# Splitting the heads' weight units on GpSimd by four half-width instructions in place of two full-width ones

## The diff under test

The units of the heads go through a new function. It takes each of the two steps (high part, low part) in two instructions, one for columns 0 to 511 and one for 512 to 1023. The semaphores are raised by the second instruction of each pair, as often as before. All other units (the output projections, the feed-forward network, the first two GLA units and the GLA rank unit) keep the old function.

```diff
+            def split_halves(unit, slot, count, skipped):
+
+                half = UNIT // 2
+                pool.wait_ge(slot_in[slot], count)
+                nc.gpsimd.tensor_tensor(ring_hi[slot][:, 0:half], ring_raw[slot][:, 0:half],
+                                        ones[:, :].to_broadcast([P, half]), ALU.mult)
+                nc.gpsimd.tensor_tensor(ring_hi[slot][:, half:UNIT], ring_raw[slot][:, half:UNIT],
+                                        ones[:, :].to_broadcast([P, half]), ALU.mult).then_inc(unit_hi, 1)
+                pool.wait_ge(unit_hi, unit + (1 - skipped))
+                nc.gpsimd.tensor_tensor(ring_lo[slot][:, 0:half], ring_raw[slot][:, 0:half],
+                                        ring_hi[slot][:, 0:half].bitcast(F32), ALU.subtract)
+                nc.gpsimd.tensor_tensor(ring_lo[slot][:, half:UNIT], ring_raw[slot][:, half:UNIT],
+                                        ring_hi[slot][:, half:UNIT].bitcast(F32), ALU.subtract).then_inc(unit_split, 1)
+
...
             def head_units(K, i, s0=0):
                 for s in range(s0, K["units"]):
-                    split(i * K["units"] + (K["unit0"] + s), s, slot_count(K["n"], i, s), skipped=(0 if K["n"] == "h" else 4))
+                    split_halves(i * K["units"] + (K["unit0"] + s), s, slot_count(K["n"], i, s), (0 if K["n"] == "h" else 4))
```

## The program it belongs to

```python
def chunked_gated_linear_attention(q, k, v, logf, s0, chunk):
    # per token: S_t = diag(exp(logf_t)) S_{t-1} + k_t v_t^T,  o_t = S_t^T q_t
    ...

def hgrn2_mixer(x, s0, lb, w_in, w_out, norm_g, chunk):
    proj = x @ w_in                      # q, fz, i, g: the weight units of the heads
    q, fz, i, g = jnp.split(proj, ...)
    ...
    o, s_new = chunked_gated_linear_attention(q, k, v, logf, s0, chunk)
    gate = jax.nn.silu(g)
    return (rms_norm(o, norm_g) * gate) @ w_out, s_new

def run_trunk(x, ...):
    for i in range(DEPTH):               # 2: HGRN2, then GLA (the same scheme, 4 heads)
        m, s = mixer(x, ...)
        x = layer_norm(ALPHA * x + m, ln_mix_g[i], ln_mix_b[i])
        f, c = conv_ffn(x, st_conv[i], ffn_w_up[i], ffn_conv_w[i], ffn_conv_b[i], ffn_w_down[i])
        x = layer_norm(ALPHA * x + f, ln_ffn_g[i], ln_ffn_b[i])
```

## The kernel as it stood

| what | value |
|---|---|
| median of three executions | 3089.18 us (3088.5 to 3097.56) |
| the profiled execution | 3094.78 us, its span 3092.9 us |
| mean granted clock of TensorE | 0.988 |
| TensorE matmuls busy | 2995.9 us, 97% of the span |
| VectorE busy | 1707.4 us, 55% |
| ScalarE busy | 690.6 us, 22% |
| GpSimd busy | 1009.3 us, 33% |
| chain that ended last, by engine | PE 89%, DVE 5%, ACT 2%, issue 2%, POOL 1%, DMA 1% |

### One profiled run, no edit

The page is one execution under the profiler, slowest core; times in us unless marked ns, Lnnn a source line. Parts: engine busy times, 40 slices in busy tenths (PEclk is TensorE's granted clock), DMA queues, the critical chain, the costliest instruction groups (busy, mean ns, idle before and its releaser), DMA issues.

```text
span 3092.9 us, 42638 instructions
## 1 busy us (share of the span) xinstructions
PE 2995.9 (97%) x17108; PEld 2780.6 (90%) x17108; DVE 1707.4 (55%) x2425; ACT 690.6 (22%) x1314; POOL 1009.3 (33%) x428
## 2 busy tenths in 40 slices
PE   6999999999999999999999999998999999999998
PEld 6999999987899999999987888887899999999997
DVE  3677777776654444444445565555755444444446
ACT  2333333342111111111123233233111111111112
POOL 3122222222143333333334233215034333333324
PEclk9999999999999999999999999999999999999999
DMA  3111111113111111111112112003111111111102
GB/s 121 43 37 33 42 35 35 41 42 112 38 59 42 41 41 41 41 41 41 49 60 98 37 45 70 27 29 122 40 55 42 48 41 41 41 45 43 41 28 91
DMA packets 193002, 155.82 MB, mean 50 GB/s; under 512 B 10252, under 2 KB 176204, under 8 KB 192844
## 3 DMA queue, kind: packets, MB, share of 16 engines
q1 hardware_dynamic: 192920, 154.64, 16.2%
HBM read 135.34 MB, written 19.28 MB: 50 GB/s over the span
## 4 chain that ended last, share of the span: by engine, by line
PE 89%; DVE 5%; ACT 2%; issue 2%; POOL 1%; DMA 1%; POOLq 0%; SPq 0%; ACTq 0%; DVEq 0%
PE bank L684 26%; PE bank L686 26%; PE bank L685 26%; PE bank L858 5%; PE bank L716 1%; PE bank L771 1%; DVE h_c L1381 1%; PE bank L779 1%; PE bank L786 1%; PE bank L763 1%; DVE stats L1299 1%; PE bank L706 1%; DVE xt_lo L1293 0%; PE bank L823 0%; ACT xt_hi L1031 0%
## 5 line engine op out<-in xcount | busy, mean ns | idle before, releaser
L623 POOL TENSOR_TENSOR ring_hi<-ring_raw,ones 128x1024 fp32r<-128x1024 f32 x197 | 440.6, 2237 | 1957.2 <-DMA ring_raw<-in_ffn_w_up 736.7
L684 PE MATMUL bank<-xt_hi,ring_hi 128*128 128x384 f32 (+1 forms) x2712 | 913.9, 337 | 8.9 <-DVE xt_lo L1287 5.8
L685 PE MATMUL bank<-xt_lo,ring_hi 128*128 128x384 f32 (+1 forms) x2712 | 909.6, 335 | 0.0
L686 PE MATMUL bank<-xt_hi,ring_lo 128*128 128x384 f32 (+1 forms) x2712 | 909.6, 335 | 0.0
L684 PEld LDWEIGHTS bank<-xt_hi,ring_hi 128*128 128x128 f32 (+1 forms) x2712 | 509.4, 188 | 17.4 <-DVE xt_lo L1287 7.1
L685 PEld LDWEIGHTS bank<-xt_lo,ring_hi 128*128 128x128 f32 (+1 forms) x2712 | 509.6, 188 | 4.4 <-issue 1.7
L686 PEld LDWEIGHTS bank<-xt_hi,ring_lo 128*128 128x128 f32 (+1 forms) x2712 | 509.4, 188 | 1.9
L626 POOL TENSOR_TENSOR ring_lo<-ring_raw,ring_hi 128x1024 fp32r<-128x1024 f32 x197 | 504.1, 2559 | 15.5
L684 PE MATMUL bank<-ring_hi,xt_hi 128*128 128x256 f32 (+1 forms) x1152 | 401.3, 348 | 6.4 <-POOL ring_lo L626 6.4
L686 PE MATMUL bank<-ring_hi,xt_lo 128*128 128x256 f32 (+1 forms) x1152 | 391.1, 339 | 0.0
L685 PE MATMUL bank<-ring_lo,xt_hi 128*128 128x256 f32 (+1 forms) x1152 | 390.9, 339 | 0.0
(11 more groups left out here) (176 smaller groups left out, 3158.4 us busy)
## 6 DMA issues: line engine op xcount, KB each, us to landing
ring_raw<-in_ffn_w_up SPq DMA_DIRECT2D x88, 512.0 KB, 3.9
ring_raw<-in_ffn_w_down SPq DMA_DIRECT2D x44, 512.0 KB, 4.0
ring_raw<-in_hgrn_w_in SPq DMA_DIRECT2D x16, 512.0 KB, 5.1
tm<-in_x_prompt SPq DMA_DIRECT2D x16, 512.0 KB, 6.3
ring_raw<-in_hgrn_w_in SPq DMA_DIRECT2D x32, 256.0 KB, 3.7
ring_raw<-in_gla_w_in SPq DMA_DIRECT2D x32, 256.0 KB, 4.5
x_scratch<-tm SPq DMA_DIRECT2D x9, 512.0 KB, 2.6
tm<-x_scratch SPq DMA_DIRECT2D x9, 512.0 KB, 3.4
```

Source lines behind the costliest of these rows:

```text
L623: nc.gpsimd.tensor_tensor(ring_hi[slot][:, 0:width], ring_raw[slot][:, 0:width], ones[:, :].to_broadcast([P, width]), ALU.mult).then_inc(u ...
L684: nc.tensor.matmul(dst, w_hi, x_hi, start=start, stop=False)
L685: nc.tensor.matmul(dst, w_hi, x_lo, start=False, stop=False)
L686: return nc.tensor.matmul(dst, w_lo, x_hi, start=False, stop=stop)
```

## Measured

The kernel needs nearly the same time, 0.27% less.

The change makes the kernel a little faster: 3083.38 us, the median of 13 executions (3082.04 to 3088.52), against 3092.27 us (3088.5 to 3099.36) in 13 executions of the kernel before. The ratio is 0.9973, with a 95% interval of 0.9964 to 0.9981: 0.27% or some 8 us, between 6 and 11.

A forecast was written before the change was run, and what follows sets the result against it. The prediction took TensorE to bound the kernel. Savings of 11 us over seven heads, 2 in the first head and about 1 in the scores made 14 us off, for a forecast of 3075 us, between 3064 and 3089.

The forecast's parts named there:

- The wait gets 1.6 us shorter in each head: Second head, TensorE's wait for VectorE's second multiplication: L1381 ends at 159.4 in place of 160.95, 1.6 us a head.
- Seven heads: HGRN2 heads' loop: the saving of 1.6 us a head was counted over seven heads, 11 us.
- What the wait loses, the kernel gains: HGRN2 heads: the shorter waits for VectorE were counted in full as kernel time, 11 us over seven heads.
- case for the other side: Later levels wait instead, and GpSimd's fixed cost on 54 units reaches the path by half: 3100 us; slower had chance 0.08.
- The clock gives back about 1 us in all: Scores after the wait, 3.39 us for 16 matmuls: with less idleness before them they lose about 1 us less in all.
- The first head gains 2 us: First head: the same collision, without other work to cover it, was put at 2 us saved.
- Nothing in the sum for GLA: GLA heads: little of the 30.9 us of waits was taken to be theirs, and no GLA term was counted.
- The sum: Whole kernel: 11 us for seven heads, 2 for the first head, about 1 for the scores; 14 us, capped by 30.9.

## Looking back

### Why the prediction was right about the collision and wrong about what it is worth

The main cause of the measured outcome: VectorE's multiplications wait through whole instructions of GpSimd, TensorE waits for them, and halves make that wait some 1.6 us shorter in the six HGRN2 heads beside whose scores the next head's weight units 0 and 1 are split (from 3.26 us in all six to 1.67 in five and 1.21 in the other). Behind the shorter wait TensorE's clock no longer falls, and more than half of both gains is given back one level later, where the split of unit 1 makes a new wait of 1.63 us. That the engines exclude each other is shown by two runs. With unit 1 held back until the scores were made, and no instruction shortened, the multiplication that had taken 2.38 us took 0.68 and the kernel 3065.75 us, against 3090.33 before on the same chip. With quarters in place of halves in the HGRN2 heads the wait fell to 0.21 us and the kernel took 3066.04 us.

This agrees with the Trainium skill, page "SBUF — State Buffer", section "Who interferes with whom": an instruction of VectorE with two inputs in SBUF contends with one of GpSimd that reads SBUF, as its second input comes through a read interface that the two engines share, and the shared pair of ports is an exclusive lock. The trace agrees: the multiplications that collide end about 0.55 us after an instruction of GpSimd has ended.

Point by point:

- **The wait gets 1.6 us shorter in each head.** Right: 1.59 us in the second head, whose rows the forecast used.
- **Seven heads.** Wrong: six. The units split beside a head's scores are those of the next head; beside the last of the eight heads it is the output projection's, which stay whole, and the first head was counted apart.
- **What the wait loses, the kernel gains.** This is the step that failed: the forecast put what comes behind the shortened wait at nothing. In the second head the scores begin 1.4 us earlier relative to what lies before them, the clock then gives 1.5 us more, and 1.7 us go again at the third level, where a new wait of 1.63 us stands. What stays is 1.25 us a head: over the six heads the difference of the two traces grows from 3.06 to 10.57 us, 7.5 where 11 was forecast (another trace of the same instructions up to there gives 7.6). The forecast followed the collision with unit 0 up to the second level's scores and stopped there, though the split of unit 1 follows without a pause; that later levels might wait it said, but only in its case for the other side. With the halves kept and unit 1 held back, the third level's wait was gone and 13.4 us more were won than by the halves alone.
- **The clock gives back about 1 us in all.** Wrong, it is about 1.5 us in each of five heads. Before, the granted clock was 0.57 of full over the 4 us behind the wait of 3.26 us, and 16 matmuls took 3.39 us; behind the wait of 1.67 us it was 1.00, and they took 2.05. This is why TensorE's busy time fell by 8.0 us with the same matmuls. In the fourth head the clock had not fallen before, so there was nothing to win. Why it had not is not shown.
- **The first head gains 2 us.** It was 1.2 us in the two traces, and 0.2 in another trace of the same instructions, where the clock fell once more ahead of the head's scores. So a gain of that size is not shown.
- **Nothing in the sum for GLA.** That the ten waits for VectorE are hardly GLA's was right: all ten are for HGRN2's tile. But the halves lose 3.0 us at GLA's start. The prediction named this place, in its case for the other side, and put nothing of it into the sum. Before the first GLA head four units are split and TensorE waits for the last of them (6.4 us before, 7.8 after), so that GpSimd's time is the kernel's. Halves lengthen it in two ways. Undisturbed a unit takes 4.59 us in place of 4.32, over four units 1.1 us; the other 1.9 us of the 3.0 fall where VectorE works beside GpSimd and gets in between more instructions, which is read from the trace and not tested by itself. With whole instructions at this place alone TensorE's first value product came 31.50 us after the last transposition, as before the change (31.48), in place of 34.48.
- **The sum.** Forecast 11 us off for the heads, 2 for the first head and 1 for the clock, 14 together; found 7.5 (with the clock's part) and 1.2 off and 3.0 on, 5.7 together. The traces differ by 8.9 us and the medians by as much, with an interval of 6 to 11 us by the ratio. Of the 3.2 us between, 1.85 lie in the first projections and 1.3 in the last HGRN2 head, both with a fall of the clock in the trace of before that is not in that of after. The first is not the change's: a kernel that is the same as the change up to the GLA layer was 0.34 us behind the trace of before at the same place. The second came again, with 1.35 us, in that same kernel. It lies behind a wait that is about the same in all three traces (2.17 us before, 2.09 and 2.03 with halves), and why the clock does not fall there stays open. So the 1.85 us by which the traces come nearer to the forecast than its terms are chance.
- **The case for the other side, 3100 us.** It held that later levels would wait in place of the second, and that GpSimd's longer work would reach the path by half. The first came true in part, at the third level, beside a second level's wait that was half as long. GpSimd's part was real at GLA's start, and its fixed cost too (1.04 against 0.95 us, half of 1.90, for a high half). But beside the heads' scores GpSimd is not waited for, and quarters, with more fixed cost, made the kernel faster still.

### What to carry to other kernels

An engine that is off the critical path can still hold another that is on it: look for instructions of VectorE whose duration varies with the neighbour (0.69 us alone, 2.38 us beside GpSimd), and then shorten the neighbour's instructions, or, better where there is time to spare, move them behind the stretch that is waited for (3065.75 us here, in whole instructions, against 3083.38 by halves alone). Follow a collision past the first wait that it explains, as work that is only moved meets the next consumer; and where the engine with the shortened instructions is itself waited for, leave it its long ones. There, compare the time from a common start to the end of the wait, and not the wait. An idle stretch of TensorE may cost nearly half as much again in clock as in waiting (here about 1.5 us behind 3.26), so read the clock of the matmuls behind the wait too.

### What the runs showed of the hardware

- Which engine goes first when both wait is not always strict turn-taking. With halves the first one of a head took 3.35 us where 1.04 is its own time: by its own time it stood from 148.55 to about 150.9 us, while VectorE ran two instructions in a row (1.22 and 1.35 us). Behind it, between the multiplications, each engine got one instruction in turn.
- The fixed part of an instruction of GpSimd is small here. A low part of 1024 columns takes 2.37 us and one of 512 takes 1.29, so 1.08 us for 512 columns and about 0.2 us fixed. The Trainium skill, page "GPSIMD Engine Reference", section "Instruction dispatch", gives about 2.5 cycles an element for two inputs; at the 1.2 GHz of the same page that is an estimate of 1.07 us for 512 columns, and the trace agrees.
